# The router's product with its operands turned over, split over two column halves of TensorE

## The edit

The router's product exchanges its operands: the weights `w_r` (128 x 64) are now held in TensorE and the tokens (128 x 128) stream. Even chunks of the features are summed in rows 0 to 63 of `p_lt`, odd chunks in rows 64 to 127. ScalarE copies `p_lt` to `lt`, and one more product, of `lt` with two identities of 64 stacked (`both`), adds the halves and turns them back into `p_log`. In tiles 0 to 5 the product stands in the middle of `mix(t + 2)` and the sum of the halves behind `rank(t - 1)`. In tiles 6 and 7 the product stands behind the first part of the shared product and ahead of the rank, and the sum of the halves stands behind the second part of the shared product.

```diff
+        both = sb("both", [P, N_EXPERTS], f32)
+        lt = sb("lt", [P, 2, P], f32)
+        p_rank, p_lt, p_log = p_o[:, 0:N_EXPERTS], p_log[:, P:2 * P], p_log[:, 0:N_EXPERTS]
...
 def mix(t):
+                routed = t - 2
                 for half in range(2):
                     cols = slice(half * 512, (half + 1) * 512)
                     for kk in range(4):
                         nc.tensor.matmul(p_m[:, t % 2, cols], oT[:, t % 2, kk, :], w_o[:, 4 + kk, cols], start=(kk == 0), stop=False)
+                if routed >= 0:
+                    route(routed)
                 for half in range(2):
...
 def route(t):
                 for kk in range(KD):
-                    last = nc.tensor.matmul(p_log, k.x1T[:, kk, t * P:(t + 1) * P], w_r[:, kk, :], start=(kk == 0), stop=(kk == KD - 1))
-                last.then_inc(logits, 1)
+                    s = kk % 2
+                    last = nc.tensor.matmul(p_lt[s * N_EXPERTS:(s + 1) * N_EXPERTS, :], w_r[:, kk, :], k.x1T[:, kk, t * P:(t + 1) * P],
+                                            start=(kk < 2), stop=(kk >= KD - 2))
+                last.then_inc(lt_done, 1)
+
+            def add_halves(t):
+                if t == 0:
+                    pe.wait_ge(both_done, 1)
+                pe.wait_ge(lt_kept, t + 1)
+                nc.tensor.matmul(p_log, lt[:, t % 2, :], both[:, :], start=True, stop=True).then_inc(logits, 1)
...
                 else:
                     pe.wait_ge(mix_read, 2 * t + 2)
                     shared(t + 2 - T, 0)
+                    route(t)
                 if t:
                     rank(t - 1)
-                route(t)
                 if t + 2 >= T:
                     shared(t + 2 - T, 1)
+                add_halves(t)
...
 ScalarE, in each tile
+                act.wait_ge(lt_done, t + 1)
+                nc.scalar.activation(lt[:, t % 2, :], p_lt, ACT.Copy).then_inc(lt_kept, 1)
                 act.wait_ge(logits, t + 1)
                 nc.scalar.activation(score[:, t % 2, :], p_log, ACT.Sigmoid).then_inc(score_done, 1)
...
 VectorE, once
+            nc.vector.tensor_tensor(both[:, :], k.ident[:, 0:N_EXPERTS], k.ident[:, N_EXPERTS:], ALU.add).then_inc(both_done, 1)
```

More of the change, by code:

```diff
@@ L1177, in mix_norm_route @@
         p_log = ps("p_log", [P, 512])
-        p_rank, p_log = p_o[:, 0:N_EXPERTS], p_log[:, 0:N_EXPERTS]
+        both = sb("both", [P, N_EXPERTS], f32)
+        lt = sb("lt", [P, 2, P], f32)
+        p_rank, p_lt, p_log = p_o[:, 0:N_EXPERTS], p_log[:, P:2 * P], p_log[:, 0:N_EXPERTS]
         wr_in, ln_in = sem("wr_in"), sem("ln_in")
@@ L1187, in mix_norm_route @@
         var_done, std_done, x1_done = sem("var_done"), sem("std_done"), sem("x1_done")
+        both_done, lt_done, lt_kept = sem("both_done"), sem("lt_done"), sem("lt_kept")
         x_turned, xT_act, logits = sem("x_turned"), sem("xT_act"), sem("logits")
```

## The computation

```python
mix = jnp.concatenate([s, a], axis=-1) @ w_o
x1 = _layer_norm(DEEPNORM_ALPHA * x + mix, ln1_g, ln1_b)
# in _moe:
scores = jax.nn.sigmoid((xt @ w_router).astype(jnp.float32))     # 1024 x 64
choice = scores + router_bias
...
_, top_idx = lax.top_k(jnp.where(exp_mask, choice, -jnp.inf), TOP_K)
...
shared = (jax.nn.silu(xt @ ws_gate) * (xt @ ws_up)) @ ws_down
```

## Where the time went without the edit

| what | value |
|---|---|
| time, median of 3 runs | 1506.14 us (1503.84 to 1507.15) |
| the profiled execution, its own time | 1501.9 us |
| its span in the trace | 1500.1 us |
| granted TensorE clock, mean of the span | 0.983 |
| TensorE busy, whole span | 1396.7 us (93%) |
| VectorE busy, whole span | 796.7 us (53%) |

### Its profile

How to read it: one execution, slowest core, us unless ns; L and a number is a source line. 1 busy time by engine, 2 the same in 40 slices (tenths; PEclk the granted TensorE clock), 3 DMA queues, 4 the chain that set the end, 5 groups by cost and what they waited for, 6 DMA issues and landing times.

```text
span 1500.1 us, 17021 instructions
## 1 busy us (share of the span) xinstructions
PE 1396.7 (93%) x5222; PEld 713.9 (48%) x5222; DVE 796.7 (53%) x1420; ACT 368.6 (25%) x737; POOL 613.8 (41%) x590
## 2 busy tenths in 40 slices
PE   6999999999997999998999999999999999999980
PEld 3544666666664455553444444444444444444430
DVE  3575999999986248892433333333333333333326
ACT  0214656665655112210010010100101001001015
POOL 0008445555500003352345555555555555455520
PEclk9999999999999999999999999999999999999995
DMA  9406100100134600161789999999999999999946
GB/s 236 69 39 75 19 14 14 19 18 14 43 99 161 246 29 29 43 239 55 295 299 367 376 361 374 358 364 375 362 371 370 351 373 365 368 374 355 325 106 237
DMA packets 116392, 322.15 MB, mean 215 GB/s; under 512 B 46454, under 2 KB 66574, under 8 KB 91378
## 3 DMA queue, kind: packets, MB, share of 16 engines
q1 hardware_dynamic: 92930, 261.99, 47.7%
q0 software_dynamic: 23408, 59.45, 16.3%
HBM read 276.45 MB, written 51.72 MB: 219 GB/s over the span
## 4 chain that ended last, share of the span: by engine, by line
DMA 38%; PE 8%; issue 4%; DVE 2%; POOLq 1%; ACT 0%; POOL 0%; ACTq 0%; SPq 0%
DMA sum_d<-moe_y,moe_idx 37%; PE moe_p_gu L1713 4%; PE moe_p_s L1749 2%; PE moe_p_y L1733 2%; DVE all_x_sb L1927 1%; DVE all_x_sb L1922 1%; DMA moe_xg<-x_d,moe_idx 1%; PE moe_p_h L1721 0%; DMA all_x_sb<-sum_d 0%; POOLq L1655 0%; POOL moe_xg L1659 0%; POOLq L1696 0%; ACT moe_junk L1829 0%; DVE moe_y L1861 0%; POOLq L1656 0%
## 5 line engine op out<-in xcount | busy, mean ns | idle before, releaser
L1844 DVE STREAM_TRANSPOSE moe_xgT<-moe_xg 128x1024 f32<-128x1024 f32 x65 | 132.1, 2032 | 418.9 <-DMA moe_xg<-x_d,moe_idx 411.8
L1659 POOL DMA_INDIRECT moe_xg<-x_d,moe_idx x260 | 264.5, 1017 | 116.0 <-issue 60.2
L1733 PE MATMUL moe_p_y<-mixers_ring_b,moe_hT 128*128 128x512 f32 x520 | 233.9, 592 | 0.9 <-DVE moe_hT L1855 0.9
L1713 PE MATMUL moe_p_gu<-mixers_ring_b,moe_xgT 128*128 128x512 f32 x512 | 225.0, 592 | 0.0
L1670 POOL DMA_INDIRECT sum_d<-moe_y,moe_idx x65 | 105.8, 1627 | 240.9 <-DMA sum_d<-moe_y,moe_idx 206.0
L1781 ACT ACTIVATE moe_sig<-moe_p_gu 128x256 f32<-128x256 f32 x65 | 25.0, 385 | 583.9 <-PE moe_p_gu L1713 583.9
L1733 PEld LDWEIGHTS moe_p_y<-mixers_ring_b,moe_hT 128*128 128x128 f32 x520 | 98.7, 190 | 125.0 <-issue 123.9
L1713 PEld LDWEIGHTS moe_p_gu<-mixers_ring_b,moe_xgT 128*128 128x128 f32 x512 | 95.1, 191 | 107.1 <-issue 107.1
L1239 POOL DMA_INDIRECT slot_d<-all_entry,all_dest_i x48 | 48.5, 1009 | 221.2 <-DVE all_dest_i L1485 209.0
L714 PE MATMUL att_p_s<-latents_kT,att_qT 128*128 128x512 f32 x256 | 123.5, 605 | 0.7 <-ACT att_v_last L889 0.7
L1713 PE MATMUL moe_p_gu<-mixers_ring_a,moe_xgT 128*128 128x512 f32 x272 | 119.5, 592 | 0.0
(11 more groups left out here) (324 smaller groups left out, 1928.0 us busy)
## 6 DMA issues: line engine op xcount, KB each, us to landing
mixers_ring_b<-in_we_down_dram SPq DMA_DIRECT2D x65, 1024.0 KB
mixers_ring_b<-in_we_gate_dram SPq DMA_DIRECT2D x32, 1024.0 KB
mixers_ring_b<-in_we_up_dram SPq DMA_DIRECT2D x32, 1024.0 KB
mixers_ring_a<-in_we_gate_dram SPq DMA_DIRECT2D x17, 1024.0 KB
mixers_ring_a<-in_we_up_dram SPq DMA_DIRECT2D x17, 1024.0 KB
mixers_o<-in_we_gate_dram SPq DMA_DIRECT2D x16, 1024.0 KB
mixers_o<-in_we_up_dram SPq DMA_DIRECT2D x16, 1024.0 KB
moe_xg<-x_d,moe_idx POOLq DMA_INDIRECT x260
```

Source lines behind the costliest of these rows:

```text
L1659: nc.gpsimd.indirect_dma_start(xg[:, u, g, :], None, x1_quarters, bass.IndirectOffsetOnAxis(ap=idx[:, c, g:g + 1], axis=0), bounds_check=N ...
L1713: last = nc.tensor.matmul(p_gu[:, u, :], xgT[:, u, kk, :], k.moe_gu[v][:, :, kk * F:(kk + 1) * F], start=(kk == 0), stop=(kk == KD - 1))
L1733: last = nc.tensor.matmul(p_y[:, half * 512:(half + 1) * 512], hT[:, u, kk, :], k.moe_dn[v][:, kk * D + half * 512:kk * D + (half + 1) * 512],
L1844: nc.vector.transpose(xgT[:, u].rearrange("p k (g i) -> p g k i", g=NQ), xg[:, u].rearrange("p g (j k) -> p g k j", k=KD)).then_inc(x_turn ...
```

## Measured

Change in run time: +0.48%.

The changed kernel takes 1514.30 us (median of 5 runs, 1512.42 to 1514.58) against 1507.15 us (median of 5 runs, 1503.84 to 1508.43). The ratio is 1.0048, 95% interval [1.0038, 1.0058]: slower by 0.48%, some 7.2 us, between 5.7 and 8.7 us.

A forecast was written before the change was run, and what follows sets the result against it. TensorE was taken to bound the kernel: 7.1 us loss in the last tile plus 1.8 us clock minus 4.7 us gain is 4.2 us, so 1510.3 us, range 1506.8 to 1515 us; slower 0.65.

The forecast's parts named there:

- TensorE sets the pace, so what its queue gains or loses reaches the end: Around the change TensorE is busy for all 20.00 us from 600 to 620 us, so its queue's changes reach the end.
- The two halves run side by side: In the turned router product, even and odd chunks overlap in the array's halves; sixteen records take about 0.98 us.
- A gain of 0.59 us a tile, 4.7 us over eight: Router product per tile: 1.79 us falls to about 0.98 us, plus 0.22 us for the sum of the halves.
- A loss of 7.1 us in the last tile: Last tile's routing, no longer covered by the shared product, leaves 9.1 us open instead of 2.05 us.
- 1.8 us for the clock: After TensorE idles some 6 us in the last tile, the slowed clock adds 1.8 us to the records behind.
- The sum: Whole kernel: 7.1 us loss plus 1.8 us clock minus 4.7 us gain makes 4.2 us slower, so 1510.3 us.
- The way to "not slower": Clock holds and sixteen halves cost 0.86 us: loss 7.1 - 5.7 = 1.4 us, time 1507.5 us; chance of within 0.28, faster 0.07.

The follow-up runs named there:

- the delay alone: Kernel before, with tile 7's router product moved behind the second shared part and no operands turned: 1515.44 us against 1507.63 us, ratio 1.0052.

## Review

### Why the prediction was right in its direction and its main step, and wrong in two sizes

The main cause of the 7.2 us (1507.15 to 1514.30 us) is the place of the sum of the halves in the last tile. It stands behind the second shared part, so that sigmoid, selection, rank and placement of the last tile lie open with nothing for TensorE to do but the small rank products (7.10 us of waiting), and TensorE's clock falls meanwhile (2.78 us in the records behind); the swap saves only 2.96 us ahead of that. With that one sum put ahead of the shared part, and all else as changed, the kernel took 1508.36 us, 1.0007 [0.9998, 1.0015] of the kernel before, against 1.0048 [1.0038, 1.0058] with the sum behind it; so the swap itself costs nothing that could be measured, and gains nothing either: in its trace 0.85 us of the saving reach the long product, and the clock takes 1.7 us there. With the delay alone, and the old product, it took 1515.44 us, 1.0052 [1.0032, 1.0071].

Step by step:

- **TensorE sets the pace, so what its queue gains or loses reaches the end.** This held up to the end of the second shared part of the last tile: a middle tile took 16.94 us and not 17.28 us, with TensorE busy throughout. It does not hold to the end of the stage: with the sum put early the queue was 2.8 us ahead at that point (the second shared part starts at 661.17 and takes 6.92 us, so 668.09 - 520.40 = 147.69 us from the turning of tile 2's attention output, against 150.45 us before), but the long product that follows came only 0.85 us earlier, since VectorE's selection for the last tile then ends last (at 668.99, with the rank that needs it at 669.09).
- **The two halves run side by side.** Right: sixteen records took 1.02 us, 0.064 us each, where 0.98 us was forecast from attention's records of the same form (0.061 us each) and one after the other would have been 16 x 0.11 us = 1.8 us. The Trainium skill, TensorEngine Tiling (Array Packing), "When to Use Tiling", names this form for a streamed operand of 64 columns: swap it with the stationary one and use two column tiles; this trace agrees, 1.79 to 1.02 us.
- **A gain of 0.59 us a tile, 4.7 us over eight.** Wrong in size: 0.34 us a middle tile, 2.96 us in all. The sum of the halves was as forecast, 604.43 - 604.21 = 0.22 us. What was left out is the change of the array's form. The halves of the mix, 16 records each, take 595.83 - 588.86 = 6.97 and 603.82 - 596.85 = 6.97 us; before they took 6.86 and 6.87 us (611.18 - 604.32 and 618.05 - 611.18). So 0.10 us is lost on the way into the halved array and 0.10 us on the way out. The weight loads in the trace show where (timeline, TensorE's weight loads, changed kernel):

```profile
594.88 0.19 PEld L1277 LDWEIGHTS mix_p_m<-mixers_ring_b,mix_oT 128*128 128x128 f32 x1 [0.24 <-issue]
595.82 0.85 PEld L1305 LDWEIGHTS mix_p_log<-mixers_ring_b,mix_w_r 128*64 128x64 f32 x16 [0.76 <-issue]
596.85 0.30 PEld L1285 LDWEIGHTS mix_p_m<-mixers_ring_b,mixers_ring_a 128*128 128x128 f32 x2 [0.17 <-issue]
```

  A load of the same form starts 0.24 us behind the end of the last one, under a running product. The first load of another form starts at 595.82, together with its own product (595.83), after 0.76 us; and the first load back at 596.85 likewise starts with its product. That the 0.10 us is this load, no longer hidden, is inferred from these times; no run took it apart from the rest, so the cause stays open.
- **A loss of 7.1 us in the last tile.** Right to the tenth: from the end of the second shared part to the next long product 9.15 us passed and not 2.05 us. It could be read from the profile before, since the chain from the score to that product was all there, hidden under a shared part: it took 8.78 us before and 8.78 us after.
- **1.8 us for the clock.** Right in kind, too small: the 64 records behind the idle time took 30.47 us against 27.69 us, 2.78 us. With the idle time filled by six useless products the granted clock stayed at 1.00, the 64 records took 27.69 us, and the kernel took 1512.76 us, 1.0030 [1.0019, 1.0041]. The 1.8 us came from one other idle time in the profile before, at the border to the expert stage, of about the same length (5.37 us; 5.64 us here); it was right for that place (29.48 - 27.69 = 1.79 us), but what such an idle time costs varies (below). The Trainium skill, TensorE: Matmul & The Clock Gate, "Why this matters for your kernels", advises to leave no long idle gap between bursts of products; this trace agrees, with 2.78 us for a gap of 5.64 us.
- **The sum.** 7.10 + 2.78 - 2.96 = 6.92 us, against 7.1 + 1.8 - 4.7 = 4.2 us forecast; from the turning of tile 2's attention output to the expert stage the two traces differ by 6.96 us. The predicted 1510.3 us missed the measured 1514.3 us by 4.0 us, 2.7 us by these two terms, and 1.0 us since the kernel before was at 1507.15 us in the comparison and not at 1506.14 us; 0.3 us is left, within the noise. Both sizes erred to the same side.
- **The way to "not slower": the clock holds, and a pair of halves costs no more than one record of today.** Neither came: a pair took 1.02 / 8 = 0.13 us against 0.11 us, and the clock fell. The bound was also reckoned a little low: eight records of 1.79 / 16 us are 0.90 us and not 0.86 us, which makes a loss of 1.7 us and not 1.4 us.

### What to carry to other kernels

When a step of a chain is split in two and the second half is put behind other work, look at the last round of the loop by itself: what covers the chain in the middle rounds is used up there, and 0.3 us a round in the middle is soon outweighed by one open chain at the end (here 2.96 us saved in all against 9.88 us lost). Work that doesn't depend on anything (here a shared product of 7 us) belongs behind the last instruction that others wait for, not ahead of it. A change of the array's form is best priced by the distance from the start of the group before it to the start of the group behind it, as the records of the product alone don't show what it takes from its neighbours.

### What the runs showed of the hardware beyond what was expected

The clock's price for an idle time isn't fixed. At the border to the expert stage TensorE is idle for 5.37 to 5.40 us in all five traces; the 64 records behind it took 29.48 us before the change, 29.45 us with it and 29.29 us with the delay alone, but 30.77 us with the sum put early and 30.80 us with the idle time filled, where 64 records at full clock took 27.69 us: 1.6 to 3.1 us. What differs is how long the clock stays at 0.50 (1.2 GHz) once the records have begun. In slices of 1 us it is back at about 709.8 before the change, 3.3 us behind the first of the 64 records, and likewise after 3.3 us with the change and 3.0 us with the delay alone; with the sum put early it takes 5.9 us and with the idle time filled 6.0 us.

And the clock can fall behind short gaps, once the engine is busy again: with the sum put early, idle times of 0.83 and 2.07 us with four small records between them were followed by 3.4 us at 0.50, from about 672.4, and 29.38 us for the 64 records; with the idle time filled, gaps of 0.41 and 2.07 us left it at 1.00. These runs don't tell what decides between the short and the long stay, nor between falling and holding.
